# The second feed-forward block as seven quarter products, with the lower halves of its up weights made on VectorE

**Trace summary.** How to read it: one execution, slowest core, us unless ns; L and a number is a source line. 1 busy time by engine, 2 the same in 40 slices (tenths; PEclk the granted TensorE clock), 3 DMA queues, 4 the chain that set the end, 5 groups by cost and what they waited for, 6 DMA issues and landing times. The chain is left out here.

```text
span 3288.5 us, 40636 instructions
## 1 busy us (share of the span) xinstructions
PE 2941.8 (89%) x15957; PEld 2527.7 (77%) x15957; DVE 1851.1 (56%) x2924; ACT 1028.3 (31%) x1466; POOL 908.9 (28%) x301
## 2 busy tenths in 40 slices
PE   4989998799999999979677578889989899999996
PEld 3888996788888888867566566788779688888885
DVE  7627765555555455572689878854336533333336
ACT  5424443232221222231456445633222111111111
POOL 1213331112333233341123512211121233323333
PEclk9989997799999999989788879999999999999998
DMA  6732323411111111101314222231001111111111
GB/s 226 265 103 71 84 64 132 160 34 52 52 39 64 38 51 38 70 21 63 90 61 136 85 66 53 63 116 44 27 20 71 65 52 50 39 51 51 51 51 51
DMA packets 112339, 240.06 MB, mean 73 GB/s; under 512 B 53524, under 2 KB 72471, under 8 KB 99015
## 3 DMA queue, kind: packets, MB, share of 16 engines
q1 hardware_dynamic: 107175, 220.70, 20.6%
q10 hardware_dynamic: 4320, 14.29, 1.3%
q0 software_dynamic: 704, 3.15, 0.3%
HBM read 202.58 MB, written 38.67 MB: 73 GB/s over the span
## 5 line engine op out<-in xcount | busy, mean ns | idle before, releaser
L1081 PE MATMUL psum<-h_hi,w_hl 128*128 128x512 f32 x2432 | 751.6, 390 | 16.8 <-DVE ffn_relu L1658 12.8
L1070 POOL TENSOR_TENSOR w_hl<-w_raw,w_hl 128x2048 fp32r<-128x2048 f32 x65 | 324.0, 4984 | 862.9 <-ACT w_hl L1064 862.9
L1081 PEld LDWEIGHTS psum<-h_hi,w_hl 128*128 128x128 f32 x2432 | 456.9, 188 | 113.7 <-issue 18.4
L1098 PE MATMUL psum<-w_hl,ffn_a_hi 128*128 128x512 f32 x1600 | 494.3, 390 | 6.5 <-DVE residual L1421 6.5
L1081 PE MATMUL psum<-h_lo,w_hl 128*128 128x512 f32 x1216 | 473.9, 390 | 0.0
L451 PE MATMUL psum<-w_hl,h_hi 128*128 128x256 f32 (+1 forms) x1920 | 355.8, 288 | 29.6 <-POOL w_hl L414 15.2
L1098 PEld LDWEIGHTS psum<-w_hl,ffn_a_hi 128*128 128x128 f32 x1600 | 301.4, 188 | 69.5 <-DVE residual L1421 6.9
L414 POOL TENSOR_TENSOR w_hl<-w_raw,w_hl 128x2048 fp32r<-128x2048 f32 (+2 forms) x40 | 184.8, 4622 | 565.5 <-ACT w_hl L406 565.5
L1064 ACT ACTIVATE w_hl<-w_raw 128x2048 fp32r<-128x2048 f32 x65 | 124.6, 1916 | 692.3 <-PE psum L1098 355.0
L451 PEld LDWEIGHTS psum<-w_hl,h_hi 128*128 128x128 f32 x1920 | 307.1, 197 | 31.3 <-POOL w_hl L414 15.8
L1098 PE MATMUL psum<-w_hl,ffn_a_lo 128*128 128x512 f32 x800 | 311.9, 390 | 0.0
(11 more groups left out here) (387 smaller groups left out, 5073.3 us busy)
## 6 DMA issues: line engine op xcount, KB each, us to landing
w_raw<-in_w_up SPq DMA_DIRECT2D x38, 1024.0 KB, 4.7
w_raw<-in_w_down SPq DMA_DIRECT2D x27, 1024.0 KB, 5.0
ada_w<-in_w_ada ACTq DMA_DIRECT2D x26, 512.0 KB, 4.7
w_raw<-in_w_in_T SPq DMA_DIRECT2D x12, 1024.0 KB, 6.8
ada_w<-in_w_ada SPq DMA_DIRECT2D x22, 512.0 KB, 5.2
w_raw<-in_xa_wkv SPq DMA_DIRECT2D x8, 1024.0 KB, 5.4
w_raw<-in_w_in_G SPq DMA_DIRECT2D x8, 648.0 KB, 5.0
p1G<-sb_stage SPq DMA_DIRECT2D x16, 324.0 KB, 3.5
```

The source lines that it names most:

```text
L1070: pool.tensor_tensor(self.k.w_lo[s][:, :], self.k.w_raw[s][:, :], self.k.w_hi[s][:, :].bitcast(F), ALU.subtract).then_inc(self.k.wsem["w_r ...
L1081: m = pe.matmul(k.bank[b][:, :], w[:, t * CW + f * P:t * CW + (f + 1) * P], h[:, t, half * 512:half * 512 + 512], start=t == 0 and w is w_ ...
L1098: m = pe.matmul(k.bank[4 + out % 4][:, :], a[f][:, tile * P:(tile + 1) * P], w[:, f * D + half * 512:f * D + half * 512 + 512], start=f == ...
```

**Starting point.**

| quantity | value |
|---|---|
| median of 3 runs | 3290.83 us (3290.61 to 3293.72) |
| the profiled execution's span | 3288.5 us |
| TensorE busy, whole span | 2941.8 us (89%) |
| VectorE busy, whole span | 1851.1 us (56%) |
| ScalarE busy, whole span | 1028.3 us (31%) |
| GpSimd busy, whole span | 908.9 us (28%) |
| up and down products of this block in the chain that ended last | 10% and 10% of the span |
| granted TensorE clock, 2600 to 3260 us | 1.00 |

**Reference program.**

```python
h = x @ w_up + b_up               # 1024 x 1024 by 1024 x 4096
a = jnp.square(jax.nn.relu(h))
y = a @ w_down + b_down           # 1024 x 4096 by 4096 x 1024
x = layer_norm(DN_ALPHA * x + y, ln3_g, ln3_b)    # DN_ALPHA = 2 ** 0.25
```

**Change tried.** Both products of the block are computed by Strassen's scheme in its form with seven quarter products. The first three groups of the up product stay as they were; in each of the other 13, an operand is a quarter of a chunk of weights or a sum of quarters, and seven products of 12 matmuls replace eight of 12. The sums of the normed input are formed once, at the start, on VectorE. The quarters of each group's result are put together on VectorE from the seven banks (`corner`). The down product is no longer interleaved with the up product: it follows it. For that the activations and the three sums of them that the scheme needs are stored in DRAM (`keep`) and loaded again (`load_a`), 28 products (four passes of seven, each of 48 matmuls in two halves) are formed from them, and each product is added to one or two quarters of the residual, or to an accumulator that is added at the end. The residual itself is stored in DRAM at the start, so that its place in SBUF can hold operands, and is loaded again for the down product. The lower halves of the up weights of those 13 groups are made on VectorE instead of GpSimd; in the down product VectorE makes the lower halves of the activations and of half of the weights, GpSimd those of the other half.

```diff
+DOWN_ORDER = (6, 1, 2, 5, 3, 7, 4)
+U2, V, W, C22, C11, C12, C21 = range(1, 8)
+LEFT, RIGHT = slice(0, 512), slice(512, 1024)
+X11, X12, X21, X22 = (0, LEFT), (0, RIGHT), (4, LEFT), (4, RIGHT)
+PLACES = {6: (None,), 1: (None, X11), 2: (X11,), 5: (X12, X22), 3: (X12,), 7: (X22, X21), 4: (X21,)}
+OPERAND_AT = {1: 0, 2: 1, 4: 2, 7: 3, 5: 4, 6: 5, 3: 6}
...
+        def places(p, m):
+            return [acc[:, m, :] if to is None else k.x[:, to[0] + m, to[1]] for to in PLACES[p]]
...
+        def half_free(e, u):
+            if u == 0 or u == 1:
+                e.wait_ge(prod, nth(G - 1, 7) + 1)
+            elif u < 4:
+                e.wait_ge(prod, 7 * (G - PLAIN))
+            elif u % 2:
+                e.wait_ge(bank_mm, 4 * ((u - 4) // 2 + 1))
+            else:
+                e.wait_ge(half_mm, (u - 4) // 2 + 1)
...
+                def keep(g):
+                    sp.wait_ge(squared, g + 1)
+                    sp.dma_start(operands[g, :, 0:3 * H], ro[:, 0:3, :].rearrange("p a n -> p (a n)")).then_inc(kept_a, 16)
+                    sp.wait_ge(a_sums, 4 * g + 4)
+                    sp.dma_start(operands[g, :, 3 * H:7 * H], ro[:, 3:7, :].rearrange("p a n -> p (a n)"))\
+                      .then_inc(kept_s, 16)
...
+                def load_down(pair):
+                    j, h, at = pair // 4, pair % 4 // 2, pair % 2
...
+                def load_a(u):
+                    q, h = u // 2, u % 2
+                    p, j = product(q)
+                    pair, at = 4 * j + 2 * h, OPERAND_AT[p]
+                    sp.wait_ge(kept_a, 16 * (pair + 2))
+                    sp.wait_ge(kept_s, 16 * (pair + 2))
+                    if u < 4:
+                        sp.wait_ge(prod, nth(G - 1, 7) + 1)
+                    else:
+                        sp.wait_ge(a_lo, u - 3)
+                    sp.dma_start(a_raw[u % 4][:, :, :], operands[pair:pair + 2, :, at * H:(at + 1) * H]
+                                 .rearrange("g p n -> p g n")).then_inc(a_in[u % 4], 16)
...
+                for g in range(PLAIN, G):
+                    split_done(g)
+                    if g + 2 < G:
+                        load_raw(g + 2)
+                    elif g == G - 2:
+                        load_down(0)
+                        sp.wait_ge(s_lo, 4)
+                        load_down(2)
+                        load_down(3)
+                    else:
+                        load_down(1)
+                    keep(g - 1)
+                for u in range(4):
+                    load_a(u)
+                sp.wait_ge(prod, nth(G - 1, 3) + 1)
+                for m in range(4):
+                    sp.dma_start(k.x[:, 2 * m:2 * m + 2, :].rearrange("p a n -> p (a n)"),
+                                 x_kept[:, 2 * m * D:2 * (m + 1) * D]).then_inc(x_back, 16)
+                keep(G - 1)
+                for q in range(Q):
+                    if q % 7 == 0 and q // 7 + 1 < J:
+                        j = q // 7 + 1
+                        if j == 1:
+                            sp.wait_ge(prod, 7 * (G - PLAIN))
+                            sp.wait_ge(kept_a, 16 * G)
+                            sp.wait_ge(kept_s, 16 * G)
+                        else:
+                            sp.wait_ge(td, 8 * (j - 1))
+                            sp.wait_ge(b_lo_pool, 7 * (j - 1))
+                            sp.wait_ge(b_lo_dve, 7 * (j - 1))
+                        for pair in range(4 * j, 4 * j + 4):
+                            load_down(pair)
+                    for u in (2 * q + 4, 2 * q + 5):
+                        if u < 2 * Q:
+                            load_a(u)
+                    if q == Q - 7:
+                        sp.wait_ge(scaled, NT)
+                        sp.dma_start(grow[:, :], rows(gain)).then_inc(rows_in, 16)
+                        sp.wait_ge(td, 8 * (J - 1))
...
+                def up(g, p):
+                    n, at = nth(g, p), 4 * (g % 2)
...
+                    w_hi, w_lo = (blocks(slot(n)[:, part, :]) for part in range(2))
+                    h_hi, h_lo = A[p]
+                    for t in range(4):
+                        for m, (w, h) in enumerate(((w_hi, h_hi), (w_lo, h_hi), (w_hi, h_lo))):
+                            mm = pe.matmul(k.bank[bank][:, :], w[:, t, :], h[:, t, :],
+                                           start=t == 0 and m == 0, stop=t == 3 and m == 2)
+                    mm.then_inc(prod, 1)
+                for g in range(PLAIN):
+                    plain(g)
+                for g in range(PLAIN, G):
+                    for p in UP_ORDER:
+                        up(g, p)
+                def down(q, h):
+                    p, j = product(q)
+                    u = 2 * q + h
+                    ah, al, bh, bl = halves[u % 4]
+                    pe.wait_ge(a_lo, u + 1)
+                    pe.wait_ge(b_lo_pool if h else b_lo_dve, q + 1)
+                    if q == 0 and h == 0:
+                        pe.wait_ge(dve_out, 7 * (G - 1 - PLAIN))
+                    if q == 1 and h == 0:
+                        pe.wait_ge(dve_out, 7 * (G - PLAIN))
+                    for m in range(4):
+                        if h == 0 and q > 1:
+                            pe.wait_ge(evac, evacuated_whole(q - 2, m))
+                        for a in range(2):
+                            for n, (x_, w) in enumerate(((ah, bh), (ah, bl), (al, bh))):
+                                mm = pe.matmul(k.bank[bank_set(q) + m][:, :], x_[:, a, m * P:(m + 1) * P], w[:, a, :],
+                                               start=h == 0 and a == 0 and n == 0, stop=h == 1 and a == 1 and n == 2)
+                        if h == 1:
+                            mm.then_inc(bank_mm, 1)
+                    if h == 0:
+                        mm.then_inc(half_mm, 1)
+                for q in range(Q):
+                    for h in range(2):
+                        down(q, h)
 
...
+                def upper(g, p):
+                    if g < G:
+                        n = nth(g, p)
...
+                        else:
+                            act.wait_ge(prod, n - 7)
+                        if p == 1:
+                            act.wait_ge(raw_in[g % 2], 16 * ((g - PLAIN) // 2 + 1))
+                        if p in (5, 7, 6, 4):
+                            act.wait_ge(t_done, 4 * (g - PLAIN) + {5: 1, 7: 2, 6: 3, 4: 4}[p])
+                        act.activation(blocks(slot(n)[:, 0, :]), up_operand(g, p), ACT.Copy).then_inc(op_hi, 1)
...
+                def half_upper(u):
+                    q, h = u // 2, u % 2
+                    if q < Q:
+                        p, j = product(q)
+                        half_free(act, u)
+                        act.wait_ge(a_in[u % 4], 16 * (u // 4 + 1))
+                        act.activation(halves[u % 4][0][:, :, :], a_raw[u % 4][:, :, :], ACT.Copy).then_inc(a_hi, 1)
+                        if p in (1, 2, 3):
+                            act.wait_ge(w_in[j % 2], 64 * (j // 2 + 1))
+                        else:
+                            act.wait_ge(td, 8 * j + {5: 2 * h + 1, 6: 2 * h + 2, 7: h + 5, 4: h + 7}[p])
+                        act.activation(halves[u % 4][2][:, :, :], down_operand(j, p, h), ACT.Copy).then_inc(b_hi, 1)
...
+                for g in range(PLAIN, G):
+                    upper(g + 1, 1)
+                    if g > PLAIN:
+                        square(g - 1)
+                    first_sum(g)
+                    upper(g + 1, 6)
+                    upper(g + 1, 5)
+                    upper(g + 1, 7)
+                    upper(g + 1, 2)
+                    if g == G - 1:
+                        half_upper(0)
+                        half_upper(1)
+                    upper(g + 1, 3)
+                    upper(g + 1, 4)
+                square(G - 1)
+                for u in range(2, 2 * Q):
+                    half_upper(u)
                 act.wait_ge(eps_made, 1)
                 for p in range(NT // 2):
...
+                for q in range(Q):
+                    p, j = product(q)
+                    u = 2 * q + 1
+                    pool.wait_ge(b_hi, u + 1)
+                    pool.tensor_tensor(halves[u % 4][3][:, :, :], down_operand(j, p, 1),
+                                       halves[u % 4][2][:, :, :].bitcast(F), ALU.subtract).then_inc(b_lo_pool, 1)
...
+                def sums(g):
+                    dve.wait_ge(squared, g + 1)
+                    reached(dve, kept_s, 16 * g)
+                    at = 4 * g
...
+                    dve.wait_ge(a_sums, at + 3)
+                    dve.tensor_tensor(ro[:, 6, :], ro[:, 1, :], ro[:, 5, :], ALU.subtract).then_inc(a_sums, 1)
...
+                def w_sums(g):
+                    if g < G:
+                        s, at = g % 2, 4 * (g - PLAIN)
...
+                        dve.tensor_tensor(blocks(t1[:, :]), weight(s, 0, 1), weight(s, 0, 0), ALU.subtract).then_inc(t_done, 1)
+                        dve.wait_ge(t_done, at + 1)
...
```

(216 more changed lines are left out.)

243 lines of the change are left out of this document (165 added, 78 removed).

**After the run.** The edit saved 1.7% of the run time.

The changed kernel takes 3234.03 us (median of 4 runs, 3230.54 to 3235.97) against 3290.72 us of the kernel before: a ratio of 0.9828, 95% interval 0.9814 to 0.9843. The work ahead of the touched block does not end at the same time in each of them: TensorE's first transposes there begin at 2546.81 us before the change and at 2548.26 us after it, 1.45 us later, and over all profiled executions of this case that start lies between 2543.49 and 2553.00 us. VectorE is busy 65% of the span now (before 56%) and TensorE still 89%.

What follows compares the result with a forecast made beforehand. The prediction took TensorE to bound the end of the kernel and summed 3290.8 - 78.9 (matmuls saved) + 19 (stall between up and down) - 4 (tail) + 3 (small waits) = 3230 us, with a range of 3208 to 3264.

Steps and rivals of the forecast that it cites:

- The saved matmuls are all on the path: Up and down products: 348 fewer TensorE matmuls at 0.2267 us each, worth 78.9 us, all of it on the path.
- VectorE fits beside the seven products: Up product: VectorE has 15.2 us of work per 19.0 us group, and the ring of eight operands lets it run ahead.
- The count of 63 us for seven down products: Down product: VectorE's 29 passes at 1.23 us and 40 additions at 0.69 us, about 63 us of 76.2 us.
- The strongest way to the other side: VectorE's SBUF passes slow to 2.12 us per 1024 elements: 73 us more, ending near 3303 us; slower by over 0.2%: 0.04.
- A stall where down follows up: Third down product waits for activations queued behind other transfers, 13 us, then 6 us while VectorE scales the residual and catches up.
- The rate was taken at 380 GB/s: Full transfer rate, from 265 GB/s with 0.7 of the engines busy; 4 MB then take 11 us.
- Small waits of 3 us in the first groups: First groups of the block: small waits add about 3 us.
- The tail 4 us shorter: End of the kernel: about 4 us less, since four tiles are normed ahead of the last product.

**Why the prediction held in its total and missed most of its smaller terms.**

The change was forecast to bring 3290.8 to 3230 us and brought 3234.03 us. The main cause of the gain is that TensorE, which had no gap in the block but one of 12.8 us at its start, has 348 of 3072 matmuls fewer, at 0.2267 us each 78.9 us. With these matmuls put back, and no work for any other engine, the kernel took 3305.99 us, 72 us more than the changed kernel (in the profiled executions 77.1 us more from the start of the block to TensorE's last matmul). The 55.4 us between the profiled executions of before and after come apart like this:

| term | us | read from |
|---|---|---|
| 348 fewer matmuls | -78.9 | 0.2267 us each |
| wait at the start of the block | -10.2 | 12.8 to 2.6 |
| slow clock after this wait | +0.6 | 24.32 - 21.76 against 46.71 - 43.52 |
| the block and this wait reached later, by work that the change does not touch | +1.3 | 2572.2 to 2573.5 |
| up matmuls a little slower | +2.3 | 1092 x (0.2288 - 0.2267) |
| waits between up and down | +22.4 | 13.6, 6.2 and 2.6 |
| slow clock after these waits | +7.0 | 331.5 us from the first down wait's end to TensorE's end, less 304.7 for 1344 matmuls and 19.8 of waits |
| tail behind TensorE's end | +0.1 | 26.4 to 26.5 |

**The saved matmuls are all on the path: right.** The count is 1380 and 1344 instead of 1536 each. The price was 0.2267 us each; the up matmuls came to 0.2288 us, and putting the 348 back brought 72 of 78.9 us in the medians.

**VectorE fits beside the seven products: right.** It was counted at 15.2 us of work per 19.0 us group in the up product; the up matmuls ran on at 0.2288 us with no wait. With the lower halves of the up weights on GpSimd instead the kernel took 3235.22 us, so their place on VectorE neither makes nor costs the gain. The count of 63 us for seven down products, of 76.2, was too low: VectorE is 94% busy there, about 72 us. A pass for a lower half takes 1.22 us alone and up to 3.4 us beside a pass of GpSimd, 1.66 us on average for the activations. The strongest way to the other side was taken from such an average, 2.12 us for 1024 elements; that group has a median of 1.28 us and single passes of up to 5.6 us. The slowing that it named came, in a few passes; TensorE waited for VectorE for 6.2 us at 2926 us and not after 2932 us.

**A stall where down follows up: the mechanism was right, and its size, 13 + 6 = 19 us, a little small.** The loads for the third down product were issued at 2897.50 us behind 4 MB of down weights and landed 11.30 us later; TensorE waited 13.6 us for them, then 6.2 us for VectorE, which still had the residual to scale, and ahead of both 2.6 us for the first loads. The 19 us named the first two, which measured 19.8; the wait for the first loads was not foreseen. VectorE's scaling and one of its lower halves took 6.5 us more beside GpSimd than they take alone, about the length of the 6.2 us wait, so that its size was met for a reason that the estimate did not name. With four loads issued ahead of those weights the kernel took 3210.78 us and the waits fell to 3.0 us. The rate was taken at 380 GB/s from the shares of the page, and the trace shows 430 GB/s in this stretch. By the Trainium skill (DMA: Bandwidth & Descriptors, section "Where 436 GB/s comes from") 435 GB/s is what the 16 ports into SBUF can take together; the trace agrees with 430. By the same section of the Trainium skill the HBM side, at about 358 GB/s per core, is what binds transfers between HBM and SBUF; this trace, with one core at work, shows 430 for them.

**The slow clock after each wait: left out of the sum.** A wait of TensorE costs more than its length: when the 13.6 us wait ended the granted clock was 0.50, and 1.9, 2.3 and 2.8 us were lost behind the three waits, 7.0 us together, counted from the matmuls between them at 0.2267 us each. The Trainium skill (TensorE: Matmul & The Clock Gate, section "What's actually happening") tells that the default of this clock is the throttled one and that activity releases it; the trace agrees, with 0.50 at the end of the 13.6 us without a matmul and 1.00 from 2918 us until the next wait.

**Small waits of 3 us in the first groups: wrong in sign, and the largest miss.** A small wait came, 2.6 us, but what stood at the start of the block before was not looked at: VectorE scaled the residual in eight passes ahead of the first relu, and TensorE waited 12.8 us for it. The change makes this scaling later and the relus of the first groups on ScalarE, and that wait is gone; the 2.6 us are for GpSimd's lower half of weights. In the kernel before, putting the scaling behind the first relu, with nothing else changed, took it to 3276.49 us, 13.9 us less. So about 10 us of the measured gain come from an order of passes that could be had without the seven products.

**The tail 4 us shorter: not seen.** Four tiles are normed ahead of the last product's additions, as the prediction said, but their statistics and the additions of the product before fill VectorE, which finishes the last additions 4.3 us after TensorE's end (3210.9 against 3206.6 us), where it was 2.3 us before. What follows the last addition is 22.2 us instead of 24.1. From TensorE's end the tail is 26.5 us, before 26.4 us: 2 us were gained and lost again.

The stall was sized 3 us too small, the clock (7.0 us), the slower up matmuls (2.3 us) and the tail (4 us) were missed on one side, together 17 us. On the other side stands the start, 8 us gained where 3 us of loss were added. That the sum came within 4 us of the measured time is in part luck: the misses cancel, and the largest is a wait of the old order that the prediction did not know of.

**What to carry to other kernels.**

Where TensorE has no gaps, an algorithm with fewer matmuls is worth nearly count times pace (72 to 77 of 78.9 us here), less the new waits that it brings (22.4 us and 7.0 us of slow clock here), and the other engines need only fit on average if buffers and a ring of operands let them run ahead. Look at the seams: where one phase follows another, list the queue of transfers in the order of issue, and put the small load that is needed next ahead of megabytes that are needed much later; here four loads moved were worth 23 us. An average duration can hide a few long passes among many short ones, so look at single passes before a wait or a cost is taken from it. Look for waits of the old order that a rewrite removes by the way, and don't credit them to the new scheme.

**What the runs showed of the hardware.**

Two of the first sums of the input in the changed kernel took three times as long as their like. VectorE's timeline, then GpSimd's (start, us, operation):

```profile
2569.18 2.28 DVE L2074 TENSOR_TENSOR ffn_x<-h_hi 128x2048 f32<-128x2048 f32 x1
2571.49 6.68 DVE L2075 TENSOR_TENSOR ffn_x<-ffn_x,h_lo 128x2048 f32<-128x2048 f32 x1
2578.21 6.53 DVE L2076 TENSOR_TENSOR ffn_x<-ffn_x,h_lo 128x2048 f32<-128x2048 f32 x1
```

```profile
2571.46 4.56 POOL L1072 TENSOR_TENSOR w_hl<-w_raw,w_hl 128x2048 fp32r<-128x2048 f32 x1 [9.09 <-ACT w_hl L1066]
2576.21 6.38 POOL L1072 TENSOR_TENSOR w_hl<-w_raw,w_hl 128x2048 fp32r<-128x2048 f32 x1 [0.19 <-ACT w_hl L1066]
```

GpSimd's pass began 0.03 us before VectorE's, and VectorE's took 6.68 us, close to 4.56 + 2.29: the numbers fit an engine that waits until the other is done rather than one that goes slower. GpSimd's next pass fits it too: it began at 2576.21 us, while VectorE held on to 2578.17 us, and ended at 2582.59 us, 4.42 us after that; VectorE's next pass, begun at 2578.21 us, ended 2.15 us after GpSimd's. The Trainium skill (SBUF — State Buffer, section "Who interferes with whom") says that a VectorE instruction with two inputs in SBUF contends with a GpSimd instruction that reads SBUF, and that such contention is an exclusive lock; the trace agrees, with 6.68 us against 2.29 us. Passes of VectorE with one input in PSUM kept their 0.68 us on average in the down product, where GpSimd is busy a quarter of the time; four of them took 2.39 us in a row from 3176.96 us, beside a pass of GpSimd that began at 3176.50 us. With the lower halves of the up weights on GpSimd, some of VectorE's sums, with both inputs in SBUF, went from 0.69 to 1.66 us.
